# The RG-LRU stage of a two-branch backbone block: own-token projections in plain fp32, the weight split taken from GpSimd, gates of a block behind its own projections

## The chip, the cores and the metric

The program runs on the 8 cores of one Trainium2 chip at once. Every core computes 128 of the 1,024 latent tokens of the output; there is no exchange between cores. The metric is the device time in microseconds of the slowest core.

## The reference, cut to what matters

The block works on 256 context and 1,024 latent tokens of width 1,024. Its first sub-layer makes one input projection and feeds two token mixers: a gated DeltaNet and, what is touched here, a bidirectional RG-LRU:

```python
xc = (seg_dwconv1d(xb, w_conv, n_ctx, LRU_CONV // 2) + b_conv).astype(f32)
xd = to_dirs(xc, xc, n_ctx)                  # forward and backward copy
r = gate(w_rg, b_rg)                         # sigmoid of a block-diagonal product
i = gate(w_ig, b_ig)
log_a = -LRU_C * r * jax.nn.softplus(-lam.astype(f32))[:, None, None]
a = jnp.exp(log_a)
inp = jnp.sqrt(-jnp.expm1(2.0 * log_a)) * (i * xd)
_, h = lax.associative_scan(lambda e, l: (e[0] * l[0], l[0] * e[1] + l[1]), (a, inp), axis=2)
h = from_dirs(h, n_ctx)
return (h * jax.nn.gelu(yb.astype(f32))).astype(out_dtype)
```

`xb` and `yb` are two slices of the input projection `u @ w_in`. Two more slices (`mg`) become the merge gates by a sigmoid.

## The kernel before

The program is a row of stages with a barrier behind each: `norm_and_modulate`, `decay_gates`, `project` (q, k, v, z), `rg_lru`, `deltanet`, `merge_and_ffn`. Channels lie on the 128 partitions, tokens along the free dimension. In `rg_lru` the width of 1,024 is 8 blocks `m` of 128 channels, and each block has four jobs (`JOBS`, kind 0 to 3): the x projection over all tokens that the core needs (`GROUPS`: 396, 396, 264 and 260 columns, 1,316 with the convolution's rims), the y projection, and two merge gates, each of the last three over the core's own 256 tokens (`OWN`).

The input `u` is kept as two parts in the rounded format fp32r, `u_hi + u_lo`. Each weight block of 128 x 1,024 is loaded raw by SyncE (three raw slots), and GpSimd makes `hi` (L516) and `lo = raw - hi` (L518) of it (`split_weight`, four slots). `dense` (L899 to L912) then does three products for each of the eight k tiles, hi*hi, lo*hi and hi*lo: 24 per group. GpSimd also multiplies the input gates `ig` by `xc` (`products`, L885).

TensorE's order in block m is: job 0, job 1, the gates of block m-1, job 2, job 3. The gate products are plain fp32: for each of 4 gate tiles 512, 512 and 256 columns, 12 chunks through four PSUM banks (L921); the profile shows two instructions for each plain fp32 product. ScalarE evacuates them with a sigmoid into `r` (two directions) and `ig` (L1056), makes `a` (L1061), a tanh (L1065), and the square root `q` (L1070). The evacuation of kind 1 and the gates wait on `y_step`, that is for VectorE's last step of an earlier block:

```python
if g == 0:
    wait(e, y_step, 2 * m - 1)
```

VectorE's order in block m is: `convolve(m)` (16 operations, L962 and L965), then of block m-1 `direction` (two mask multiplies, L973) and `scans`: squares (L979), add-and-multiply (L983), `ig*q` (L988), the forward scan over 1,280 columns (L990), the backward scan in eight pieces, each started from the one before (L998), `y` from both (L1002, L1005). The scans write into `r`.

## Time and profile before

| | us |
|---|---|
| median of the runs before (2223.76 and 2226.87) | 2225.32 |
| the profiled execution, its own time | 2226.78 |
| its span on the slowest core (core 1) | 2225.0 |
| spans of the eight cores | 2205.0 to 2225.0 |
| RG-LRU stage in it, first instruction to last `y` | 650.3 to 1089.3 |

Core 1 over the whole span: TensorE busy 75%, VectorE 62%, GpSimd 45%, ScalarE 41%; the mean granted clock of TensorE is 0.852. Times in the rows are microseconds from the start of the span on core 1. PE is TensorE's products, PEld its weight loads, DVE is VectorE, ACT ScalarE, POOL GpSimd, SP SyncE; a q behind a name is that engine's queue. The duration of a product contains the time that it takes to drain, so a steady rate is read from the distance of two starts. L12 is line 12 of the kernel.

### The profile page before, as it was taken

What the parts mean: (1) busy time and instruction counts of PE and PEld (TensorE: products, weight loads), DVE (VectorE), ACT (ScalarE), POOL (GpSimd) and SP (SyncE); (2) the same over time, 40 slices, a digit from 0 to 9 for tenths busy, and PEclk for the clock granted to TensorE, in tenths of its full rate; (3) what the DMA queues carried; (4) which work ended last, traced back from release to release, by engine and by line L of the source; (5) the groups of instructions that cost most, each with busy time, mean ns of one, the idle gap of its engine ahead of it and who ended that gap; (6) DMA issues with size and microseconds to landing.
All of it is one profiled execution on the core that took longest, in us unless ns stands there. A gap on an engine that the chain in (4) does not pass through costs nothing. (4 is left out here: it accounts for less than half of the span.)

```text
span 2225.0 us, 27216 instructions; the slowest of 8 cores (2205.0 to 2225.0 us)
## 1 busy us (share of the span) xinstructions
PE 1661.9 (75%) x10350; PEld 1469.8 (66%) x10350; DVE 1378.1 (62%) x2001; ACT 901.2 (41%) x1501; POOL 993.7 (45%) x613
## 2 busy tenths in 40 slices
PE   7787777777849666666168898988888587777776
PEld 3447766666749555554067887887887586676775
DVE  1542445555427888888435665656656474988886
ACT  3311333333333444444335455554454236333333
POOL 0106444444327666663145655555556132444443
PEclk9888788888879877777569999999999788988887
DMA  8733212221123111110223002002000262455452
GB/s 258 223 109 104 74 68 70 78 79 60 41 102 95 48 48 48 52 39 8 59 88 95 15 13 96 15 20 89 13 15 1 73 217 89 150 153 161 151 162 66
DMA packets 68192, 186.03 MB, mean 84 GB/s; under 512 B 10544, under 2 KB 33200, under 8 KB 64864
## 3 DMA queue, kind: packets, MB, share of 16 engines
q1 hardware_dynamic: 57696, 158.05, 23.3%
q10 hardware_dynamic: 10368, 26.25, 3.2%
q8 instruction: 84, 1.38, 0.3%
q14 instruction: 44, 0.36, 0.1%
HBM read 162.69 MB, written 21.58 MB: 83 GB/s over the span
## 5 line engine op out<-in xcount | busy, mean ns | idle before, releaser
L1306 POOL TENSOR_TENSOR d_am<-d_at,d_level 128x512 fp32r<-128x512 f32 (+1 forms) x224 | 257.4, 1164 | 313.8 <-PE d_ps_x L1398 179.7
L1871 POOL TENSOR_TENSOR m_w_lo<-m_raw,m_w_hi 128x1024 fp32r<-128x1024 f32 x76 | 185.0, 2450 | 252.9 <-ACT m_w_hi L1866 252.7
L1552 DVE TENSOR_TENSOR d_tt<-d_tt,d_ps_x 128x512 fp32r<-128x512 f32 (+1 forms) x192 | 123.8, 651 | 174.6 <-PE d_ps_x L1407 173.3
L619 PE MATMUL p_ps_d<-u_hi,p_w_hi 128*128 128x396 f32 (+3 forms) x640 | 204.6, 320 | 11.5 <-POOL p_w_lo L518 11.5
L619 PE MATMUL p_ps_d<-u_hi,p_w_lo 128*128 128x396 f32 (+3 forms) x640 | 202.4, 316 | 0.0
L619 PE MATMUL p_ps_d<-u_lo,p_w_hi 128*128 128x396 f32 (+3 forms) x640 | 202.0, 316 | 0.0
L1714 ACT ACTIVATE d_ut<-d_ps_u 128x512 fp32r<-128x512 f32 (+1 forms) x192 | 107.6, 572 | 185.2 <-PE d_ps_u L1412 178.4
L921 PE MATMUL l_ps_g<-l_xc,l_wg 128*128 128x512 f32 (+1 forms) x192 | 87.9, 617 | 117.3 <-ACT l_r L1056 117.3
L1709 ACT ACTIVATE d_xs<-d_ps_x 128x512 fp32r<-128x512 f32 (+1 forms) x224 | 125.0, 574 | 117.4 <-PE d_ps_x L1398 96.9
L909 PE MATMUL l_ps_d<-u_hi,l_w_hi 128*128 128x256 f32 (+3 forms) x448 | 142.4, 318 | 20.2 <-POOL l_w_lo L518 17.9
L1407 PE MATMUL d_ps_x<-d_xs,d_ut 128*128 128x256 f32 x720 | 125.1, 299 | 38.6 <-ACT d_xs L1709 37.7
L921 PEld LDWEIGHTS l_ps_g<-l_xc,l_wg 128*128 128x128 f32 x192 | 42.6, 229 | 160.4 <-ACT l_r L1056 130.5
L516 POOL TENSOR_TENSOR l_w_hi<-l_raw,consts 128x1024 fp32r<-128x1024 f32 x32 | 93.8, 2931 | 116.0 <-PE l_ps_d L909 109.2
L909 PE MATMUL l_ps_d<-u_hi,l_w_lo 128*128 128x256 f32 (+3 forms) x448 | 141.1, 315 | 0.0
L909 PE MATMUL l_ps_d<-u_lo,l_w_hi 128*128 128x256 f32 (+3 forms) x448 | 140.6, 314 | 0.0
L516 POOL TENSOR_TENSOR p_w_hi<-p_raw,consts 128x1024 fp32r<-128x1024 f32 x32 | 92.0, 2874 | 105.7 <-DMA p_raw<-in_w_in 87.6
L1407 PEld LDWEIGHTS d_ps_x<-d_xs,d_ut 128*128 128x128 f32 x720 | 102.6, 200 | 52.6 <-ACT d_xs L1709 52.0
L619 PEld LDWEIGHTS p_ps_d<-u_hi,p_w_hi 128*128 128x128 f32 x640 | 127.4, 199 | 11.8 <-POOL p_w_lo L518 11.6
L1866 ACT ACTIVATE m_w_hi<-m_raw 128x1024 fp32r<-128x1024 f32 x120 | 122.8, 1048 | 26.3 <-DMA m_raw<-in_w_merge 19.7
L2087 DVE SCALAR_TENSOR_TENSOR m_cacc<-m_img,par,m_cacc 128x128 f32<-128x128 f32 x224 | 130.3, 648 | 0.0
L675 DVE TENSOR_SCALAR p_cv<-p_pad,par 128x1313 f32<-128x1313 f32 x16 | 27.6, 1726 | 164.2 <-ACT p_pad L749 164.2
L619 PEld LDWEIGHTS p_ps_d<-u_hi,p_w_lo 128*128 128x128 f32 x640 | 127.6, 199 | 0.2
(330 smaller groups left out, 4948.5 us busy)
## 6 DMA issues: line engine op xcount, KB each, us to landing
m_raw<-in_w_up SPq DMA_DIRECT2D x64, 512.0 KB, 3.6
p_raw<-in_w_in SPq DMA_DIRECT2D x32, 512.0 KB, 3.6
l_raw<-in_w_in SPq DMA_DIRECT2D x32, 512.0 KB, 3.6
m_raw<-in_w_down SPq DMA_DIRECT2D x32, 512.0 KB, 3.6
a_ada_w<-in_w_ada SPq DMA_DIRECT2D x14, 1024.0 KB, 10.0
m_raw<-in_w_merge SPq DMA_DIRECT2D x24, 512.0 KB, 4.9
g_ada_w<-in_w_ada SPq DMA_DIRECT2D x10, 1024.0 KB, 9.1
d_rbt<-decay_scratch SPq DMA_DIRECT2D x60, 128.0 KB, 3.9
```

The lines of the kernel that those rows point to most:

```text
L516: e.tensor_tensor(w.hi[:, slot], w.raw[:, raw], sh.ones.unsqueeze(1).broadcast_to([P, KT, P]), ALU.mult).then_inc(w.hi_ok[slot], 1)
L619: mm = e.matmul(ps_d[no % 3][:, 0:width], wt[:, slot, k, :], u[:, k, c0:c0 + width], start=(i == 0), stop=(i == 3 * KT - 1))
L909: mm = e.matmul(ps_d[no % 4][:, 0:width], wt[:, slot, k, :], u[:, k, c0:c0 + width], start=(i == 0), stop=(i == 3 * KT - 1))
L921: e.matmul(ps_g[n % 4][:, 0:tn], wg[:, m % 2, g], xc[:, m % 2, t0:t0 + tn], start=True, stop=True).then_inc(gate_ps, 1)
L1306: e.tensor_tensor(by_two(am[half][:, l % 2], n), by_two(at[half], n), spread(level_mask[:, s:s + n // 2, l, :]), ALU.mult).then_inc(am_ok[ ...
L1407: mm = e.matmul(of4(ps_x[half])[:, x:wide(x, n)], ut[half][:, x], xs[half][:, x:wide(x, n)], start=True, stop=True)
L1552: e.tensor_tensor(tt[half][:, 0:n], tt[half][:, 0:n].bitcast(F32), of4(ps_x[half])[:, 0:n], ALU.add).then_inc(tt_ok[half], 1)
L1709: e.activation(xs[half][:, 0:n], of4(ps_x[half])[:, 0:n], ACT.Copy).then_inc(xs_ok[half], 1)
L1714: e.activation(ut[half][:, 0:n], of4(ps_u[half])[:, 0:n], ACT.Copy).then_inc(ut_ok[half], 1)
L1866: e.activation(w.hi[:, slot], w.raw[:, slot], ACT.Copy).then_inc(w.hi_ok[slot], 1)
L1871: e.tensor_tensor(w.lo[:, slot], w.raw[:, slot], w.hi[:, slot].bitcast(F32), ALU.subtract).then_inc(w.lo_ok[slot], 1)
L2087: e.scalar_tensor_tensor(out=acc, in0=src, scalar=wt, in1=acc, op0=ALU.mult, op1=ALU.add).then_inc(tap, 1)
```

## The change

Only `rg_lru` changes.

- The three own-token jobs (kinds 1 to 3) use the raw weight block and `u_own`, a plain fp32 sum of `u_hi` and `u_lo` over the own tokens, in one plain fp32 product per k tile: 8 instead of 24. Their weights aren't split.
- Job 0 is still split into three products. Its `hi` is now a copy by ScalarE (`high`), its `lo` a subtract by VectorE (`low`), a block ahead, in two slots. There are five raw slots. The first load no longer waits for the memset of `wg`.
- GpSimd keeps the memset alone; `ig*xc` goes to VectorE (`inputs`).
- TensorE's order is job 0, 1, 2, 3, then the gates of the same block m. ScalarE evacuates the gates and computes `a` and the tanh of block m in the same turn, and takes the roots of block m-1 between the second and third evacuation of job 0 of block m.
- VectorE's order is `low(m+1)`, `convolve(m)`, `scans(m-1)`, `direction(m)`, `inputs(m)`.
- The scans write into `q` instead of `r`. ScalarE's gates wait on `m_ok` for `r` and on `h_ok` (the end of the scans of block m-1) for `ig`; `decays` waits on `h_ok` too.

```diff
     with ExitStack() as ctx:
         sb = lambda n, s, d=F32: ctx.enter_context(nc.sbuf_tensor(n, s, d))
         sem = sh.sem
-        w = WeightSlots(nc, sh, ctx, "l", 4, 3)
+        RAW, SPLIT = 5, 2
+        raw = sb("l_raw", [P, RAW, KT, P])
+        w_hi, w_lo = sb("l_w_hi", [P, SPLIT, KT, P], F32R), sb("l_w_lo", [P, SPLIT, KT, P], F32R)
+        u_own = sb("l_u_own", [P, KT, OWN])
...
+        loaded = [sem(f"l_loaded{i}") for i in range(RAW)]
+        w_hi_ok, w_lo_ok, own_ok = sem("l_w_hi_ok"), sem("l_w_lo_ok"), sem("l_own_ok")
...
+        def weights_loaded(e, n):
+            e.wait_ge(loaded[n % RAW], 16 * (n // RAW) + 16)
+
         @block.sync
         def _(e):
-            e.dma_start(mask[:], io["lru_mask"]).then_inc(mask_in, 16)
-            e.wait_ge(zero, 1)
             for n, (kind, m) in enumerate(JOBS):
-                w.load(e, n, io["w_in"][BLOCK_OF[kind] + m])
+                if n >= RAW:
+                    before, of = JOBS[n - RAW]
+                    if before == 0:
+                        e.wait_ge(w_lo_ok, of + 1)
+                    else:
+                        e.wait_ge(mm_ok, products_of(n - RAW))
+                e.dma_start(raw[:, n % RAW], io["w_in"][BLOCK_OF[kind] + m]).then_inc(loaded[n % RAW], 16)
+                if n == 0:
+                    e.dma_start(mask[:], io["lru_mask"]).then_inc(mask_in, 16)
                 if kind == 3:
+                    if m == 0:
+                        e.wait_ge(zero, 1)
 
...
         def _(e):
             e.memset(wg[:], 0.0).then_inc(zero, 1)
 
-            def products(m):
-                for d in range(2):
-                    e.wait_ge(gate_ok, GATES * m + 9 + 3 * d)
-                    e.tensor_tensor(ig[:, d], ig[:, d], xc[:, m % 2], ALU.mult).then_inc(ix_ok, 1)
-
-            AHEAD = w.slots - 1
-            for n in range(AHEAD):
-                split_weight(e, sh, w, n, mm_ok, 0)
-            for n, (kind, m) in enumerate(JOBS):
-                if n + AHEAD < len(JOBS):
-                    split_weight(e, sh, w, n + AHEAD, mm_ok, products_of(n + AHEAD - w.slots))
-                if kind == 3 and m:
-                    products(m - 1)
-            products(KT - 1)
-
         @block.tensor
         def _(e):
-            def dense(n):
-                kind, m = JOBS[n]
-                slot = n % w.slots
-                e.wait_ge(w.lo_ok[slot], n // w.slots + 1)
-                for g, (c0, width) in enumerate(GROUPS_OF[kind]):
-                    no = group_no(kind, m, g)
+            def split_dense(m):
+                e.wait_ge(w_lo_ok, m + 1)
+                for g, (c0, width) in enumerate(GROUPS):
+                    no = group_no(0, m, g)
                     wait(e, evac, no - 3)
                     i = 0
                     for k in range(KT):
-                        for wt, u in ((w.hi, sh.u_hi), (w.lo, sh.u_hi), (w.hi, sh.u_lo)):
-                            mm = e.matmul(ps_d[no % 4][:, 0:width], wt[:, slot, k, :], u[:, k, c0:c0 + width],
+                        for wt, u in ((w_hi, sh.u_hi), (w_lo, sh.u_hi), (w_hi, sh.u_lo)):
+                            mm = e.matmul(ps_d[no % 4][:, 0:width], wt[:, m % SPLIT, k, :], u[:, k, c0:c0 + width],
                                           start=(i == 0), stop=(i == 3 * KT - 1))
                             i += 1
...
+            def own_dense(n):
+                kind, m = JOBS[n]
+                no = group_no(kind, m)
+                weights_loaded(e, n)
+                if n == 1:
+                    e.wait_ge(own_ok, 1)
+                wait(e, evac, no - 3)
+                for k in range(KT):
+                    mm = e.matmul(ps_d[no % 4][:, 0:OWN], raw[:, n % RAW, k], u_own[:, k], start=(k == 0), stop=(k == KT - 1))
+                mm.then_inc(mm_ok, 1)
 
...
                         n += 1
 
             for n, (kind, m) in enumerate(JOBS):
-                dense(n)
-                if kind == 1 and m:
-                    gates(m - 1)
-            gates(KT - 1)
+                if kind == 0:
+                    split_dense(m)
+                else:
+                    own_dense(n)
+                if kind == 3:
+                    gates(m)
 
         @block.vector
         def _(e):
+            def low(m):
+                e.wait_ge(w_hi_ok, m + 1)
+                e.tensor_tensor(w_lo[:, m % SPLIT], raw[:, 4 * m % RAW], w_hi[:, m % SPLIT].bitcast(F32), ALU.subtract).then_inc(w_lo_ok, 1)
+
+            low(0)
+            own = slice(OWN_TOK, OWN_TOK + OWN)
+            e.tensor_tensor(u_own[:], sh.u_hi[:, :, own].bitcast(F32), sh.u_lo[:, :, own].bitcast(F32), ALU.add).then_inc(own_ok, 1)
 
...
-            def scans(m):
+            def inputs(m):
+                for d in range(2):
+                    e.wait_ge(gate_ok, GATES * m + 9 + 3 * d)
+                    e.tensor_tensor(ig[:, d], ig[:, d], xc[:, m % 2], ALU.mult).then_inc(ix_ok, 1)
                 for d in range(2):
 
...
                     e.wait_ge(th_ok, m * 2 + d + 1)
                     e.scalar_tensor_tensor(out=q[:, d], in0=q[:, d], scalar=1.0, in1=r[:, d], op0=ALU.add,
                                            op1=ALU.mult).then_inc(m_ok, 1)
+
+            def scans(m):
                 for d in range(2):
                     e.wait_ge(sq_ok, m * 2 + d + 1)
                     e.wait_ge(ix_ok, m * 2 + d + 1)
                     e.tensor_tensor(ig[:, d], ig[:, d], q[:, d], ALU.mult).then_inc(in_ok, 1)
                 e.wait_ge(in_ok, m * 2 + 2)
-                e.tensor_tensor_scan(r[:, 0], a[:, 0], ig[:, 0], 0.0, ALU.mult, ALU.add).then_inc(h_ok, 1)
+                e.tensor_tensor_scan(q[:, 0], a[:, 0], ig[:, 0], 0.0, ALU.mult, ALU.add).then_inc(h_ok, 1)
 
...
                     if i:
                         e.wait_ge(h_ok, m * 9 + i + 1)
-                    before = r[:, 1, parts[i - 1][0]:parts[i - 1][0] + 1] if i else 0.0
-                    e.tensor_tensor_scan(back(r), back(a), back(ig), before, ALU.mult, ALU.add).then_inc(h_ok, 1)
+                    before = q[:, 1, parts[i - 1][0]:parts[i - 1][0] + 1] if i else 0.0
+                    e.tensor_tensor_scan(back(q), back(a), back(ig), before, ALU.mult, ALU.add).then_inc(h_ok, 1)
                 e.wait_ge(h_ok, m * 9 + 9)
 
                 wait(e, y_out[m % 2], 16 * (m // 2))
-                e.tensor_tensor(y[:, m % 2], r[:, 0, OWN_C:T], r[:, 1, OWN_C:T], ALU.add).then_inc(y_step, 1)
+                e.tensor_tensor(y[:, m % 2], q[:, 0, OWN_C:T], q[:, 1, OWN_C:T], ALU.add).then_inc(y_step, 1)
                 e.wait_ge(y_step, m * 2 + 1)
                 e.wait_ge(evac, group_no(1, m) + 1)
                 e.tensor_tensor(y[:, m % 2], y[:, m % 2], gy[:, m % 2], ALU.mult).then_inc(y_step, 1)
 
             e.wait_ge(mask_in, 16)
             for m in range(KT):
+                if m + 1 < KT:
+                    low(m + 1)
                 convolve(m)
                 if m:
-                    direction(m - 1)
                     scans(m - 1)
-            direction(KT - 1)
+                direction(m)
+                inputs(m)
             scans(KT - 1)
 
         @block.scalar
         def _(e):
+            def high(m):
+                weights_loaded(e, 4 * m)
+                if m >= SPLIT:
+                    e.wait_ge(mm_ok, products_of(4 * (m - SPLIT)))
+                e.activation(w_hi[:, m % SPLIT], raw[:, 4 * m % RAW], ACT.Copy).then_inc(w_hi_ok, 1)
+
+            high(0)
...
             e.activation(lam[:, 3], lam[:, 2], ACT.Ln).then_inc(lam_s, 1)
             e.wait_ge(lam_v, 9)
 
-            def evacuate(kind, m):
+            def evacuate(kind, m, groups=(0, 1, 2, 3)):
                 for g, (c0, width) in enumerate(GROUPS_OF[kind]):
+                    if g not in groups:
+                        continue
                     no = group_no(kind, m, g)
                     e.wait_ge(mm_ok, no + 1)
...
                     col = (P_B_RG, P_B_IG)[g // 2] + d * KT + m
                     if g == 0:
 
-                        wait(e, y_step, 2 * m - 1)
+                        wait(e, m_ok, 2 * m)
+                    if g == 2:
+
+                        wait(e, h_ok, 9 * m)
                     for t0, tn in GATE_COLS:
                         e.wait_ge(gate_ps, GATES * m + n + 1)
                         e.activation(dst[:, d, t0:t0 + tn], ps_g[n % 4][:, 0:tn], ACT.Sigmoid, bias=sh.par[:, col:col + 1]).then_inc(gate_ok, 1)
                         n += 1
+
+            def decays(m):
+                wait(e, h_ok, 9 * m)
                 for d in range(2):
                     e.wait_ge(r_ok, m * 2 + d + 1)
                     c = d * KT + m
...
                 e.dma_start(sh.y_lru_d[m], y[:, m % 2]).then_inc(y_out[m % 2], 16)
 
             for m in range(KT):
-                evacuate(0, m)
+                evacuate(0, m, (0, 1))
+                if m:
+                    roots(m - 1)
+                evacuate(0, m, (2, 3))
                 if m >= 2:
                     store(m - 2)
-                evacuate(1, m)
-                if m:
-                    gates(m - 1)
-                evacuate(2, m)
-                evacuate(3, m)
-                if m:
-                    roots(m - 1)
-            gates(KT - 1)
+                if m + 1 < KT:
+                    high(m + 1)
+                for kind in (1, 2, 3):
+                    evacuate(kind, m)
+                gates(m)
+                decays(m)
             store(KT - 2)
             roots(KT - 1)
             store(KT - 1)
```

## Rows read from the trace of the kernel before

**Rows 1.** Stretches view, one turn: busy us and count by engine, granted clock
```profile
791.00:845.00 54.00, 35.55 (x194) 30.13 (x193) 47.32 (x36) 23.73 (x31) 34.60 (x11) 0.79 0.17 49
```

**Rows 2.** Timeline of VectorE, a middle turn: start us, us, engine, line, tiles
```profile
813.81 1.83 DVE L962 TENSOR_SCALAR l_xc<-l_pad,par 128x256 f32<-128x256 f32 x4
...
821.11 1.82 DVE L973 TENSOR_TENSOR l_r<-l_r,l_mask 128x768 f32<-128x768 f32 x2
...
844.45 7.28 DVE L988 TENSOR_TENSOR l_i<-l_i,l_q 128x1280 f32<-128x1280 f32 x2
851.76 4.85 DVE L990 TENSOR_TENSOR_SCAN l_r<-l_a,l_i 128x1280 f32<-128x1280 f32 x1
...
867.83 1.83 DVE L962 TENSOR_SCALAR l_xc<-l_pad,par 128x256 f32<-128x256 f32 x4
```

**Rows 3.** Timeline of VectorE, last turn, GpSimd idle
```profile
1075.34 2.88 DVE L983 SCALAR_TENSOR_TENSOR l_q<-l_q,l_r 128x1280 f32<-128x1280 f32 x2
1078.15 2.89 DVE L988 TENSOR_TENSOR l_i<-l_i,l_q 128x1280 f32<-128x1280 f32 x2
1081.08 2.82 DVE L990 TENSOR_TENSOR_SCAN l_r<-l_a,l_i 128x1280 f32<-128x1280 f32 x1
...
1084.53 3.87 DVE L998 TENSOR_TENSOR_SCAN l_r<-l_a,l_r,l_i 128x128 f32<-128x128 f32 x7
...
1088.89 0.42 DVE L1005 TENSOR_TENSOR l_y<-l_y,l_gy 128x256 f32<-128x256 f32 x1
```

**Rows 4.** Who waited for whom, 660 to 1092 us: total, times, longest
```profile
PE l_ps_g L921 <- ACT l_r L1056: 117.3, 7, 18.5
```

**Rows 5.** Source view of L1871, VectorE: minimum, median, maximum in ns
```profile
L1871 DVE TENSOR_TENSOR m_w_lo<-m_raw,m_w_hi x44: 1208/1225/3355, 1769.6 to 2190.4; 128x1024 fp32r<-128x1024 f32 x44
```

**Rows 6.** Groups by form, ScalarE, 640 to 1090 us: busy us, mean ns | idle
```profile
L1056 ACT ACTIVATE l_i<-l_ps_g,par 128x512 f32<-128x512 f32 x32 | 22.1, 690 | 13.1 <-PE l_ps_g L921 13.1
...
L1061 ACT ACTIVATE l_a<-l_r,l_lam 128x1280 f32<-128x1280 f32 x16 | 21.0, 1359 | 1.9 <-DVE l_r L973 1.8
...
L1070 ACT ACTIVATE l_q<-l_q 128x1280 f32<-128x1280 f32 x16 | 20.3, 1274 | 35.4 <-DVE l_q L983 35.2
...
L1034 ACT ACTIVATE l_pad<-l_ps_d 128x260 f32<-128x260 f32 x8 | 3.2, 394 | 7.2 <-PE l_ps_d L909 7.2
```

**Rows 7.** Page, costliest groups: the same copy in the merge stage
```profile
L1866 ACT ACTIVATE m_w_hi<-m_raw 128x1024 fp32r<-128x1024 f32 x120 | 122.8, 1048 | 26.3 <-DMA m_raw<-in_w_merge 19.7
```

**Rows 8.** Timeline of TensorE: start of the stage, gate block, a wait
```profile
663.60 0.53 PE L909 MATMUL l_ps_d<-u_lo,l_w_hi 128*128 128x396 f32 x1
663.93 0.53 PE L909 MATMUL l_ps_d<-u_hi,l_w_hi 128*128 128x396 f32 x1
...
669.24 0.34 PE L909 MATMUL l_ps_d<-u_hi,l_w_hi 128*128 128x396 f32 x1
...
674.08 0.28 PE L909 MATMUL l_ps_d<-u_hi,l_w_hi 128*128 128x264 f32 x1
...
675.04 0.28 PE L909 MATMUL l_ps_d<-u_lo,l_w_hi 128*128 128x264 f32 x1
...
708.16 8.76 PE L921 MATMUL l_ps_g<-l_xc,l_wg 128*128 128x512 f32 x24
...
738.91 0.36 PE L909 MATMUL l_ps_d<-u_hi,l_w_hi 128*128 128x256 f32 x1 [1.82 <-ACT l_pad L1034]
```

**Rows 9.** Stretches view at three levels of the clock (PEclk)
```profile
676.00:688.00 12.00, 12.00 (x93) 12.00 (x92) 6.90 (x5) 4.21 (x6) 8.24 (x5) 0.81 0.27 74
692.00:740.00 48.00, 45.62 (x288) 41.23 (x287) 45.84 (x34) 24.96 (x34) 38.01 (x14) 1.00 0.25 75
740.00:744.00 4.00, 4.00 (x19) 3.74 (x19) 4.00 (x2) 0.00 (x0) 4.00 (x2) 0.57 0.04 4
```

**Rows 10.** Timeline of GpSimd, its first split
```profile
657.97 2.34 POOL L516 TENSOR_TENSOR l_w_hi<-l_raw,consts 128x1024 fp32r<-128x1024 f32 x1 [6.76 <-DMA l_raw<-in_w_in]
```

## The prediction

> **What bounds the kernel now.** I first asked for one turn of the RG-LRU stage as a stretch, to see which engine is full. In the 54 us shown [rows 1] VectorE is busy 47.3, TensorE 35.6, GpSimd 34.6 and ScalarE 23.7: VectorE is the one to follow. Its timeline [rows 2] shows that a turn takes 54.0 us (from one start of the convolution to the next, 813.81 to 867.83) and what fills it: two multiplies over 1280 columns take 7.28, the forward scan 4.85. The last turn is the control [rows 3]: GpSimd has no work left there, and the same two multiplies take 2.89, the scan 2.82, seven pieces of the backward scan 3.87. So the same instructions cost 1.7 to 2.5 times as much while GpSimd works. Next I read who waits for whom [rows 4]: TensorE stands 117.3 us in all before the gate products, because ScalarE can't take the next block's gates until `y` of the block before has been formed (the wait on `y_step` at L1053). The stage is a loop over VectorE, slowed by GpSimd's reads, and TensorE idles half-clocked inside it.
>
> **The change, part by part.** I build the turn after the change from durations without GpSimd, then ask which loop closes last.
>
> *VectorE.* It loses GpSimd's interference on everything and gains per turn one subtract `low` (1.21, the shortest of that form on VectorE [rows 5]) and the two multiplies by `xc` (2.9, same form as the two in rows 3). Per turn: `low` 1.2, convolution 7.3 (GpSimd is idle there already [rows 2]), mask 1.8, `ig*xc` 2.9, squares 2.9 (same form), add-and-multiply 2.9, `ig*q` 2.9, scans 7.35, `y` 0.85 [rows 2, 3]: 30.1 us, not the bound any more.
>
> *ScalarE.* Twelve gate sigmoids (eight at 0.69, four at about 0.48: 7.4), two exponentials and two tanh at 1.36 (5.4), two roots (2.5), four evacuations of 0.4 to 0.5 (1.8), the new `high` of 1.05 (the same copy in the merge stage), three small ones (1.3), four table loads instead of five (1.28 each): some 24.6 us [rows 6, 7]. Not the bound.
>
> *TensorE.* The split product of the x projection stays: 24 products for each of four groups. Steps at full clock are 0.179 for 396 columns (27 steps from 669.24 to 674.08) and 0.12 for 264 (8 steps to 675.04) [rows 8], so 24 x (2 x 0.179 + 2 x 0.12) = 14.3 us. The three own-token products become plain fp32. The trace has no dense fp32 product of 256 columns; the nearest row is the gate block, plain fp32 too: 24 instructions over 5,120 columns in 8.6 us [rows 8], 1.67 ns a column, so 0.43 for 256 columns and 24 x 0.43 = 10.3 per turn. The split form took 24 x 3 x 0.12 = 8.6, so this part alone costs 1.7 us of TensorE per turn. Bounds for it: 8.6 (no dearer than now) and 20.5 (all of it at half clock); I take 10.3, as the gate block is the same kind of instruction. With the gates 8.6 the turn holds 33.2 us of TensorE at full clock.
>
> *The loop.* Call h the moment at which the backward scan of block m-1 ends. ScalarE may then overwrite `ig` with block m's gates (the new wait on `h_ok`). TensorE had run four chunks ahead into its four banks and waits with chunks 10 and 11; queued behind them is the split product of block m+1, and behind that the evacuations, `high`, `low` (VectorE takes `low` ahead of the convolution), the convolution and the scans of block m. In time:
> chunks 10 and 11: 0.9 for ScalarE to free a bank, 0.85 + 0.43 to multiply, 2.2;
> split product 14.3;
> drain and hop 0.3, last evacuation 0.4, store issue and hop 0.4 (hops are my estimate from the small gaps between such rows);
> `high` 1.05 [rows 7], `low` 1.25 with its hop [rows 5];
> convolution 7.4 with its hop [rows 2];
> `ig*q` 2.95, scans 7.35 [rows 3].
> Sum 37.6 us. What lies beside it: after h, ScalarE needs 3.8 for the six `ig` gates, a table load 1.3, exponentials and tanh 5.4, VectorE ends `m_ok` at about h+12.3 and the roots end at h+13.7, before the split product's last two groups arrive (h+14 to h+17). So `direction`, `inputs`, `decays` and `roots` cost nothing; if the split product were shorter than about 11 us they would be next. The own products (h+16.5 to h+27) and six `r` gates run beside `low`, convolution and scans; their cover is thin, some 3 us. The loads on SyncE: five raw slots, each load waits for a product or a `low` that ended more than 10 us earlier, and the gate weights' DMAs wait on gates long done. They take a few us to land and are needed no sooner than 20 us later: zero, and the bound on both sides is small.
>
> *The clock.* At the start of the stage steps of 396 columns take 0.33 until about 668 (the level of 1.2 GHz), 0.179 from 669 to 674 [rows 8]. The granted clock is 0.81 from 676 to 688, 1.00 from 692 to 740 and 0.57 over the next 4 us [rows 9], which follow a wait of 1.82 us at 738.91 [rows 8]. In the new loop TensorE stands 3 to 4 us at each h (chunk 9 ends near h-3). So I expect one short stretch at 1.2 GHz per turn, as at 740 (4 us at a mean of 0.57 are 3.4 us at 0.5): 3.4 us that do 1.7 us of work, +1.7. At the start 0.81 set in some 7 us after the clock had risen; so it would cover the last 4 us of the split product, +0.8 (bounds 0 and 2.0, the whole split product at 0.81: 16.3). Turn: 37.6 + 1.7 + 0.8 = 40.1 us; bounds 37.6 and 42.
>
> *Start.* The first load no longer waits for GpSimd's memset, and the split is 1.05 + 1.21 on ScalarE and VectorE instead of 2 x 2.35 on GpSimd after 657.97 [rows 8, 10]. TensorE starts near 659.7 instead of 662.78. Split product 17.5 (cold start), 1.8 + 1.2 + 7.4 to the end of the first convolution (687.6), own products to 689.2, gates to 697.8, second split product to 712.1, and 21.1 (the loop from the evacuation on) to the first h at 733.2.
>
> *End.* Six turns later the last block has h+12.3 for `inputs`, two roots and two `ig*q` until h+15.2, scans 7.35, `y` 0.85: h+23.4.
>
> **The sum.** 733.2 + 6 x 40.1 + 23.4 = 997.2, against 1089.3 for the last `y` now [rows 3]: 92.1 us less. What follows the stage is unchanged. The profiled execution took 2226.8, so 2134.7; the median of the runs is 1.5 lower: 2133. A change of 2% is 44 us, about what a measurement of this kernel can tell from none.
>
> A rule that speaks against the change: the Trainium skill, "TensorE: Matmul & The Clock Gate", section Seeing it yourself, says that a die with three or more cores in dense products is held at 13/16 of the clock while the load lasts. The trace differs: 0.81 from 676 to 688, then 1.00 for 48 us in which TensorE was busy almost throughout [rows 9]. By the rule every product of the new turn runs at 0.81, the third rival below.
>
> **The rivals.**
> 1. *TensorE never drops its clock.* For it: the stand is short, and 48 us at 1.00 have been seen [rows 9]. Against: a wait of 1.82 us was enough at 740. Loop 37.6: 15 us less, 2118.
> 2. *The whole split product runs at half clock.* Steps of 0.33 for 396 columns [rows 8] and 0.22 for 264 make it 26.4, the turn 49.7, end at 1054.8, gain 34.5: 2191. For it: TensorE wakes only after some 5 us at the start of the stage. Against: the stand is a few us, not the 18 of now.
> 3. *TensorE becomes the bound at 0.81.* 33.2 us of work become 39.4 (split 16.3, own 12.6, gates 10.5), and with one cold stretch 1.7 and the 0.9 at h each turn is 42: 997.2 + 11.4 + 1.5 for the two ends, 2146. For it: thin cover of the own products. The rule of the Trainium skill quoted above would bring it about.
> 4. *Slower.* One mechanism, in the own products and gates: with plain fp32 the TensorE stays at 1.2 GHz for the whole turn, so its work is 26.4 + 20.5 + 17.1 = 64 us a turn. Eight turns are 512; the end is near 1193, 104 us later: 2329. It decides once the mean clock falls under about 0.61 (33.2/0.61 = 54). Against: the dense stretches reach 1.00 under the same load.
> 5. *The change doesn't do what it says:* VectorE's long durations are not GpSimd's doing. Then its turn is some 57 us plus waits, around 2260. Rows 3 against rows 2 speak nearly alone here: same code, only GpSimd idle.
>
> **How the numbers follow.** Forecast (turn 38.5 to 41.5) 0.52, rival 1 0.15, rival 3 0.20, rival 2 0.06, rivals 4 and 5 together 0.03, and 0.04 for something between rival 3 and 2. The time is that of the forecast, 2133. Range: rival 1 at 2118 less 3 for the ends, rival 3 at 2146 plus 12 for waits that I have not seen: 2115 to 2158. Faster by over 2% (under 2181): all but rivals 2, 4, 5: 0.91; within 2%: 0.06; slower 0.03.
>
> **What would show it.** In the profile after: VectorE's multiplies over 1280 columns near 1.45 each and the forward scan 2.82 in every turn; a turn of 38 to 42 us; VectorE waiting for `high` before `low`, some 5 to 7 us per turn, its largest wait; TensorE's waits for ScalarE's gates down from 117 to some 25 us; own products at 0.43 per 256 columns; the first product near 659.7. The prediction is wrong if TensorE shows 0.5 through the split product, if own products cost clearly more than the gate block per column, or if the loop closes over something I set at nothing (a load, the roots).

## The result, and the profile after

| | before | after |
|---|---|---|
| median, us | 2227.2 (10 runs) | 2111.9 (11 runs) |
| profiled execution, us | 2226.8 | 2110.6 |
| span of its slowest core (core 1 in both), us | 2225.0 | 2108.7 |
| TensorE / VectorE / ScalarE / GpSimd busy, us | 1661.9 / 1378.1 / 901.2 / 993.7 | 1667.3 / 1265.1 / 896.6 / 737.6 |

The ratio to the kernel before is 0.946, 95% interval 0.943 to 0.950: 5.4% faster. 2133 had been forecast, with a range of 2115 to 2158: the kernel became faster, as forecast, and the time lies 3 us below the range, 21 below the forecast. (The table's medians are of all executions; ratios, and the medians of the experiments below, leave out executions in which the cores of a die ran at a lower clock throughout and took longer.)

One turn of the stage on core 1, from one `y` to the next, and two such turns later. Columns as in [rows 1]: the stretch, its length, busy time and count of TensorE, its weight loads, VectorE, ScalarE and GpSimd, granted clock, DMA share, GB/s.

```profile
732.73:769.83 37.10, 36.37 (x169) 29.48 (x168) 29.48 (x38) 23.27 (x30) 0.00 (x0) 0.92 0.24 71
806.80:843.80 37.00, 36.30 (x169) 29.38 (x168) 29.48 (x38) 23.26 (x30) 0.00 (x0) 0.92 0.23 72
```

54.0 us have become 37.0. VectorE needs 29.5 of them (30.1 forecast), TensorE is busy for 36.3. VectorE's timeline of that turn answers to [rows 2, 3]: start, duration, line, tiles, and in brackets the idle time before and what ended it.

```profile
732.73 0.42 DVE L1026 TENSOR_TENSOR l_y<-l_q 128x256 f32<-128x256 f32 x1
...
735.27 2.89 DVE L997 TENSOR_TENSOR l_i<-l_i,l_xc 128x1280 f32<-128x1280 f32 x2
...
751.12 1.23 DVE L946 TENSOR_TENSOR l_w_lo<-l_raw,l_w_hi 128x1024 fp32r<-128x1024 f32 x1 [6.83 <-ACT l_w_hi L1048]
...
759.57 2.88 DVE L1012 TENSOR_TENSOR l_i<-l_i,l_q 128x1280 f32<-128x1280 f32 x2
762.49 2.82 DVE L1014 TENSOR_TENSOR_SCAN l_q<-l_a,l_i 128x1280 f32<-128x1280 f32 x1
...
765.93 3.87 DVE L1022 TENSOR_TENSOR_SCAN l_q<-l_a,l_q,l_i 128x128 f32<-128x128 f32 x7
769.83 0.42 DVE L1026 TENSOR_TENSOR l_y<-l_q 128x256 f32<-128x256 f32 x1
...
975.74 0.42 DVE L1026 TENSOR_TENSOR l_y<-l_q 128x256 f32<-128x256 f32 x1
```

Every multiply over 1280 columns is at its 1.45, the scan at 2.82, and the largest wait of VectorE is the one for `high`. The last `y` ends at 976.6 (1089.3 before, 997.2 forecast).

The clock round the end of the backward scan (732.73 is the forecast's h) on core 1, then TensorE's timeline there:

```profile
728.00:732.00 4.00, 4.00 (x11) 2.07 (x10) 3.75 (x9) 1.27 (x3) 0.00 (x0) 0.81 0.15 54
732.00:736.00 4.00, 3.27 (x12) 1.94 (x11) 3.93 (x6) 3.25 (x7) 0.00 (x0) 0.90 0.00 0
736.00:740.00 4.00, 4.00 (x24) 4.00 (x23) 3.56 (x3) 3.99 (x4) 0.00 (x0) 1.00 0.00 0
```
```profile
713.75 10.07 PE L921 MATMUL l_ps_d<-l_u_own,l_raw 128*128 128x256 f32 x42
723.64 9.10 PE L931 MATMUL l_ps_g<-l_xc,l_wg 128*128 128x512 f32 x20
733.47 1.69 PE L931 MATMUL l_ps_g<-l_xc,l_wg 128*128 128x512 f32 x4 [0.73 <-ACT l_i L1094]
```

No 1.2 GHz anywhere in this turn. One stretch at 0.81 of some 15 us (719 to 734) lies over the own products and gates, and the split product (from 735) runs at 1.00. TensorE stands 0.73 us before chunks 10 and 11, where 3 to 4 had been forecast.

But the profiled core is not all eight. The same places on core 2 of the same execution, two consecutive turns: the four instructions of chunks 10 and 11, then the clock behind the first.

```profile
725.36 2.93 PE L931 MATMUL l_ps_g<-l_xc,l_wg 128*128 128x512 f32 x4 [3.19 <-ACT l_i L1094]
...
765.30 1.56 PE L931 MATMUL l_ps_g<-l_xc,l_wg 128*128 128x512 f32 x4 [1.06 <-ACT l_i L1094]
```
```profile
724.00:726.00 2.00, 0.64 (x1) 0.50 (x2) 1.93 (x4) 1.38 (x3) 0.00 (x0) 0.57 0.00 0
726.00:728.00 2.00, 2.00 (x5) 1.01 (x3) 2.00 (x3) 1.36 (x3) 0.00 (x0) 0.50 0.00 0
728.00:730.00 2.00, 2.00 (x7) 1.92 (x6) 1.81 (x2) 1.82 (x3) 0.00 (x0) 0.50 0.00 0
```

After a stand of 3.19 us the chunks take 2.93 instead of 1.56, the clock is at its lower level, and the turn is 39.9 us; after a stand of 1.06 it is 37.0. So the forecast's stretch at 1.2 GHz exists, on some cores in some turns. The experiments were to say when.

### The profile page after: what moved, and what is told of

Its sections match the earlier page's. It is cut to its first block and busy times, and to the rows that moved or that the text cites. A ratio compares the mean times of both kernels' runs of the same rounds, so it can differ in the third digit from the quotient of the medians.

```text
span 2108.7 us, 26769 instructions; the slowest of 8 cores (2080.9 to 2108.7 us)
## 1 busy us (share of the span) xinstructions
PE 1667.3 (79%) x10158; PEld 1464.7 (69%) x10158; DVE 1265.1 (60%) x2026; ACT 896.6 (43%) x1501; POOL 737.6 (35%) x533
## 5 line engine op out<-in xcount | busy, mean ns | idle before, releaser
L619 PEld LDWEIGHTS p_ps_d<-u_lo,p_w_hi 128*128 128x128 f32 x640 | 127.4, 199 | 0.0
L1440 PE MATMUL d_ps_x<-d_tt,d_am 128*128 128x256 f32 x720 | 121.2, 295 | 7.5 <-DVE d_tt L1594 4.4
L678 DVE SCALAR_TENSOR_TENSOR p_cv<-p_pad,par,p_cv 128x1313 f32<-128x1313 f32 x48 | 117.7, 2452 | 1.7
L1999 PE MATMUL m_ps_g<-m_yd,m_w_hi 128*128 128x256 f32 x512 | 103.1, 292 | 14.0 <-DVE m_yd L2039 10.2
L1440 PEld LDWEIGHTS d_ps_x<-d_tt,d_am 128*128 128x128 f32 x720 | 102.0, 200 | 13.1 <-issue 9.8
L749 ACT ACTIVATE p_pad<-p_ps_d 128x396 f32<-128x396 f32 (+1 forms) x64 | 28.5, 445 | 179.6 <-PE p_ps_d L619 164.2
```

The costliest lines, as they stand in the source:

```text
L619: mm = e.matmul(ps_d[no % 3][:, 0:width], wt[:, slot, k, :], u[:, k, c0:c0 + width], start=(i == 0), stop=(i == 3 * KT - 1))
L678: e.scalar_tensor_tensor(out=cv[:, which], in0=pad[:, which, t:t + CVN], scalar=taps(t, j, h), in1=cv[:, which], op0=ALU.mult, op1=ALU.add ...
L1440: mm = e.matmul(of4(ps_x[half])[:, x:wide(x, n)], am[half][:, l % 2, x], tt[half][:, x:wide(x, n)], start=True, stop=True)
L1999: mm = e.matmul(ps_g[t % 2][:, 0:OWN], wt[:, slot, k], part_of_v[:, k], start=(k == 0 and m == 0), stop=(k == KT - 1 and m == 2))
```

## The experiments

Fourteen runs in four groups, each group on one chip with the kernel before beside it; ratios are to that kernel. The changed kernel itself ran again in the third and the fourth group only, so elsewhere it is compared by ratios from different groups. "Turn" is the distance between two `y`, and a "stand" is the time that TensorE waits at h before chunks 10 and 11.

**Part of the change alone.** Only the own-token products as plain fp32; GpSimd keeps the split and `ig*xc`, and the order is that of before.

```
 @block.gpsimd
+    split(0)
+    for m in range(KT):
+        if m + 1 < KT: split(m + 1)      # w_hi, w_lo on GpSimd
+        if m: products(m - 1)            # ig *= xc on GpSimd
...
```

> The own-token projections in plain fp32, and nothing else of the change: the order of the work is that of the kernel before, and GpSimd still splits the weights of job 0 and multiplies ig by xc. GpSimd's work per turn falls from some 34.6 us to some 13. Theory 1 (VectorE is slowed by GpSimd in proportion to what GpSimd does): the turn without GpSimd would be about 37.5 us, the 34.6 us of GpSimd added 16.5, so 13 add some 6: turn 44, time 2150 to 2175. Theory 2 (the gain comes from the new order): turn still over 50, time over 2190.

Measured: 2120.6, ratio 0.951 (0.944 to 0.959). Two pairs of VectorE's multiplies beside GpSimd's work, from a profiled execution in which the granted clock was 0.81 over the whole turn and TensorE was busy for all of its 39.4 us:

```profile
827.63 3.25 DVE L1019 TENSOR_TENSOR l_q<-l_a 128x1280 f32<-128x1280 f32 x2 [5.53 <-ACT l_a L1115]
...
837.10 7.09 DVE L1030 TENSOR_TENSOR l_i<-l_i,l_q 128x1280 f32<-128x1280 f32 x2 [3.42 <-ACT l_q L1124]
```

Both expectations were too slow. Three of four weight splits fall away with the own-token jobs, and that is already most of GpSimd's work (11.7 us a turn are left of 34.6). The plain fp32 own products alone bring nearly the whole gain, by taking work from GpSimd, and what is left (`ig*q` at 7.09 instead of 2.89) takes 4.2 us more of VectorE a turn.

**The order of before, GpSimd empty.**

```
-                if kind == 3:
-                    gates(m)
+                if kind == 1 and m:
+                    gates(m - 1)
...
```
(and the evacuations, `direction`, `inputs` and the waits of before with it)

> The changed kernel with the order of the kernel before: gates of block m-1 behind the y projection of block m, direction, inputs and scans of block m-1 in one piece, the waits on y_step. GpSimd does nothing but the memset. Theory 1 (GpSimd's interference was nearly all of the loss): read from the last turn of the kernel before, the chain from y to y is 37 us without GpSimd, and low adds at most 1.2: turn 37 to 39, time 2112 to 2130. Theory 2 (the new order gives a large part): turn over 45, time over 2165.

Measured: 2110.0, ratio 0.946 (0.937 to 0.956), the changed kernel's time. A turn on core 7, and its two waits:

```profile
802.10:837.18 35.08, 35.03 (x170) 29.37 (x169) 29.48 (x38) 24.73 (x32) 0.00 (x0) 0.94 0.28 75
```
```profile
804.53 1.23 DVE L947 TENSOR_TENSOR l_w_lo<-l_raw,l_w_hi 128x1024 fp32r<-128x1024 f32 x1 [1.55 <-ACT l_w_hi L1051]
...
826.91 2.89 DVE L1013 TENSOR_TENSOR l_i<-l_i,l_q 128x1280 f32<-128x1280 f32 x2 [3.70 <-ACT l_q L1110]
```

The turn is 2 us shorter than in the changed kernel (VectorE waits 1.55 + 3.70 instead of 6.8), the tail, from the last `y` but one to the last, 7 longer (29.8 against 22.5). So no gain of the new order shows; the interval of this ratio is 1% to both sides, some 20 us.

**`ig*xc` back on GpSimd, in the new order.**

```
 @block.gpsimd
+    for m in range(KT):
+        for d in range(2):
+            e.wait_ge(gate_ok, GATES * m + 9 + 3 * d)
+            e.tensor_tensor(ig[:, d], ig[:, d], xc[:, m % 2], ALU.mult).then_inc(ix_ok, 1)
```

> The changed kernel with the two multiplies of ig by xc on GpSimd again, everything else as changed. They run from about 2 to 10 us after the end of the scans, beside the squares and the add-and-multiply. Theory 1 (the loop goes over the split product of TensorE, and VectorE has some 7 us to spare behind these steps): single multiplies of VectorE show 3 us and more instead of 1.45, but the turn stays at 37 to 38.5 us, time 2110 to 2122. Theory 2 (every us that GpSimd takes from VectorE is paid): turn 41 or more, time over 2140.

Measured: 2114.3, ratio 0.949 (0.939 to 0.958).

```profile
806.49 5.21 DVE L1002 TENSOR_TENSOR l_q<-l_a 128x1280 f32<-128x1280 f32 x2 [3.27 <-ACT l_a L1103]
...
819.27 1.23 DVE L950 TENSOR_TENSOR l_w_lo<-l_raw,l_w_hi 128x1024 fp32r<-128x1024 f32 x1 [4.76 <-ACT l_w_hi L1049]
```

The squares take 5.21 instead of 2.89, and the wait for `high` shrinks from 6.8 to 4.76: the first expectation held. In the turns (37.0 to 37.7 in 32 of the 40 on all cores) contention inside VectorE's slack costs nothing that shows; the tail, without that slack, is 1.5 us longer (23.98 against 22.47).

**Nothing but a busy GpSimd.** The changed kernel, and GpSimd multiplies two constants 24 times a block; nobody waits for it.

```
...
+    for m in range(KT):
+        e.wait_ge(evac, group_no(0, m, 3) + 1)
+        for i in range(24):
+            e.wait_ge(idle_ok, 24 * m + i + 1)
+            e.tensor_tensor(idle[:], sh.consts[:, 0:3], sh.consts[:, 3:6], ALU.mult).then_inc(idle_ok, 1)
```

> The changed kernel with useless work on GpSimd: in each turn 24 multiplies over 384 columns of constants that nobody writes, started when the last group of job 0 is evacuated; some 20 to 30 us of GpSimd per turn, beside convolution and scans. No wait of another engine on it. Theory 1 (GpSimd's reads slow VectorE's two-input instructions): the 1280-column multiplies and scans take 1.7 to 2.5 times as long, the turn goes to 45 to 52 us, the time to 2160 to 2220. Theory 2 (the splits held the kernel before up by their order and waits, not by GpSimd's being busy): turn 37, time as the changed kernel.

Measured: 2238.7, ratio 1.009 (1.005 to 1.012). A turn of 56 us on core 4:

```profile
889.11 14.76 DVE L993 SCALAR_TENSOR_TENSOR l_xc<-l_pad,par,l_xc 128x256 f32<-128x256 f32 x12
903.79 4.48 DVE L1021 TENSOR_TENSOR l_i<-l_i,l_q 128x1280 f32<-128x1280 f32 x2
908.31 3.50 DVE L1023 TENSOR_TENSOR_SCAN l_q<-l_a,l_i 128x1280 f32<-128x1280 f32 x1
...
913.18 6.08 DVE L1031 TENSOR_TENSOR_SCAN l_q<-l_a,l_q,l_i 128x128 f32<-128x128 f32 x7
```

31 us of GpSimd work from which nothing follows give back the whole gain of the change, more than either theory had said, since here it lies over the convolution: 14.76 us instead of 5.63. The 1280-column multiplies (2.24 each) and the scan (3.50) are slowed by less than in the kernel before. The prediction's last rival, that VectorE's long durations are not GpSimd's doing, is ruled out by this.

**The split a block earlier.** `high` and `low` of block m+2 behind block m, out of the loop.

```
-                if m + 1 < KT:
-                    low(m + 1)
+                if m + 2 < KT:
+                    low(m + 2)     # behind inputs(m); high likewise, behind decays(m)
```

> The changed kernel with high and low of the next block taken out of the loop: high(m+2) behind the tanh of block m, low(m+2) behind inputs(m), in VectorE's idle time. Theory 1 (the loop from the end of a scan to the next holds high and low, 2.3 us, and TensorE's own work, 33.2 us at full clock and some 36 with one stretch of 15.2 us at 0.81, is next): turn 36.0 to 36.4 us, 5 to 8 us less than the changed kernel. Theory 2 (TensorE has more room than I reckon): turn 34.8, 14 to 16 us less. Theory 3 (TensorE is the bound already): no change.

Measured: 2099.4, ratio 0.942 (0.936 to 0.948), some 10 us less than the changed kernel by the two ratios, though their intervals overlap. Core 0, which has a 0.81 stretch, and then core 3, which has none:

```profile
795.14:831.06 35.92, 35.92 (x169) 29.38 (x169) 29.48 (x38) 23.34 (x30) 0.00 (x0) 0.92 0.25 74
```
```profile
720.00:755.00 35.00, 33.64 (x168) 28.01 (x168) 29.73 (x39) 23.41 (x31) 0.00 (x0) 1.00 0.26 76
```

On core 0 TensorE is busy for all of the 35.92: it is the bound there, much as the first theory had it. On core 3 the turns are 34.75, as by the second; cores 2, 4 and 5 have the same.

**Less own-token work.** A quarter, then a half of each own projection left out.

```
-                for k in range(KT):
+                for k in range(6):      # second kernel: range(4)
```

> The changed kernel with the own-token products over 6 of the 8 k tiles (a quarter of that projection is left out), which takes 2.6 us of TensorE's work out of each turn. The stand of TensorE at the end of a scan, 0.7 us in the changed kernel, grows to some 3 us, the length that the prediction reckoned with. Theory 1 (the prediction's step: a stand of 3 to 4 us costs a stretch at 1.2 GHz each turn): turns of 39 to 40 us with granted clocks of 0.5 in them, so longer with less work. Theory 2 (such a stand leaves the clock alone, and the loop is the 37.1 us of ScalarE, TensorE's split product and VectorE): turn 37, clock never 0.5. Theory 3 (TensorE was the bound): turn 34.5.

> The same with 4 of the 8 k tiles (half of the own-token projection is left out): 5.1 us less of TensorE's work per turn, the stand at the end of a scan near 5.5 us. Theory 1 of the run before: a stretch at 1.2 GHz in every turn, turn 39 to 42 us. Theory 2: turn 37, unless this longer stand is enough where 3 us weren't; then the clock shows 0.5 here and not there.

Measured: 2105.6, ratio 0.949 (0.946 to 0.951), and 2100.7, ratio 0.946 (0.944 to 0.949). Turns are 36.97 to 36.99 in both (the sixth, without `high` and `low`, is shorter in every run), but 12 of the 40 (the first five on each core) take 38.5 to 39.8 in the first kernel. They follow stands of 3.28; after stands of 1.6 every turn was 37.0. So the turn is the loop, and TensorE's own-token work is not in it. The second kernel has a stretch at 1.2 GHz in each of these turns on every core and pays nothing, since it lies elsewhere. Core 0, the clock, then the gates:

```profile
752.00:754.00 2.00, 1.02 (x2) 0.53 (x3) 2.00 (x3) 0.00 (x0) 0.00 (x0) 0.50 0.82 313
```
```profile
763.81 1.56 PE L931 MATMUL l_ps_g<-l_xc,l_wg 128*128 128x512 f32 x4 [1.26 <-ACT l_i L1094]
```

TensorE stands ahead of the gates, waiting for the convolution; the stretch is over by 758, and the split product starts at 765 at full clock.

**The own jobs as three products in fp32r** (with job 0's weights in all, so its output is not the reference's).

```
-                    mm = e.matmul(ps_d[no % 4][:, 0:OWN], raw[:, n % RAW, k], u_own[:, k], ...)
+                    for u in (sh.u_hi, sh.u_hi, sh.u_lo):
+                        mm = e.matmul(ps_d[no % 4][:, 0:OWN], w_hi[:, m % SPLIT, k, :], u[:, k, OWN_TOK:OWN_TOK + OWN], ...)
...
```

> The changed kernel with the own-token jobs as three fp32r products per k tile, all with the weights of job 0 already split (wrong weights, so that no split is added): 24 products of 256 columns instead of 8 plain fp32. By the rows of the kernel before 24 x 0.12 = 2.9 us a job against 3.4: 1.7 us less TensorE work per turn. Theory 1 (plain fp32 costs four passes, as the gate block): a job takes 2.9 here and 3.4 in the changed kernel, at full clock; turn 37 as the loop doesn't run over it. Theory 2 (plain fp32 costs no more): same length per job.

Measured: 2114.7, ratio 0.953 (0.950 to 0.955). On the length of a job the first theory held: at full clock its products start 0.12 us apart, 2.9 us for 24, against 3.5 for a job of the changed kernel. On the turn it fell: turns of 38.6 to 39.9 with less TensorE work (one of 40.8), 37.0 in only four of the 40. Core 5, TensorE and then the clock:

```profile
758.50 2.60 PE L935 MATMUL l_ps_g<-l_xc,l_wg 128*128 128x512 f32 x4 [3.28 <-ACT l_i L1098]
```
```profile
758.00:760.00 2.00, 1.50 (x2) 0.64 (x3) 1.97 (x4) 1.97 (x4) 0.00 (x0) 0.72 0.00 0
760.00:762.00 2.00, 2.00 (x7) 1.77 (x6) 2.00 (x3) 1.52 (x3) 0.00 (x0) 0.50 0.04 8
```

This is the forecast's clock term, with the stand that it assumed.

**Both early kernels again, on a third chip.** The changed kernel and the early split, unaltered, and the early split with half of the own projections left out.

> The changed kernel once more, unaltered, as the partner of the next one on the same chip. Expected 2105 to 2115 us and turns of 37.0 us on every core, whether the 0.81 stretch shows on that core or not, since the loop and not TensorE bounds it.

> The kernel with the split made a block earlier, unaltered, in more rounds. Theory 1 (`high` and `low` were in series in the loop and are now beside it): 10 to 14 us below the changed kernel on this chip, 2095 to 2103, and a ratio to the kernel before of 0.940 to 0.945. Theory 2 (the 12 us seen so far were the chip's scatter): within 4 us of the changed kernel.

> The kernel with the split made a block earlier, and beside that each own-token product uses only the first four of its eight 128-row chunks (half of the sum is left out, so the output is not the reference's). Theory 1 (with the early split TensorE bounds the turn wherever its clock is 0.81): half of the own products is some 5 us of TensorE work less per turn, so the turn falls from the 35.9 us of core 0 to the loop without `high` and `low`, 34.5 to 35, unless the engine now stands long enough to fall to 1.2 GHz; with that stretch over the split product it is 36 to 37. Time 2090 to 2097. Theory 2 (the loop still bounds it, and 35.9 was the loop): the turn stays within 0.2 us of 35.9 and the time near 2099.

Measured: changed kernel 2110.9, ratio 0.952 (0.950 to 0.954); early split 2085.7, ratio 0.940 (0.939 to 0.941); with half of the own work 2094.2, ratio 0.944 (0.941 to 0.947). Of the first expectation the time held and the turns of 37.0 on every core fell. Six cores of the changed kernel have turns of 38.6 to 39.9 (four of them 37.0 in the first turn), with 27 to 31 us at 1.2 GHz over the six turns; and two have this, core 3:

```profile
731.77:770.88 39.11, 36.57 (x172) 29.98 (x170) 29.48 (x38) 23.37 (x30) 0.00 (x0) 0.93 0.25 68
770.88:810.45 39.57, 38.83 (x166) 31.85 (x167) 29.58 (x38) 23.48 (x30) 0.00 (x0) 0.82 0.23 67
810.45:849.75 39.30, 39.30 (x169) 32.20 (x168) 29.48 (x38) 23.37 (x30) 0.00 (x0) 0.81 0.21 68
```

TensorE at 0.81 and busy for 39.30 of 39.30: what the third rival had reckoned for its work, 39.4 us, here on two cores. The early split has turns of 34.72 to 34.76 on all eight cores at 1.00, core 0:

```profile
783.18:817.93 34.75, 33.64 (x168) 28.01 (x168) 29.48 (x38) 23.04 (x30) 0.00 (x0) 1.00 0.24 77
```

So it gains 25 us on this chip, more than either theory had said. Its loop of six turns takes 208.4 us and that of the changed kernel 231.3 to 233.2; 11 of the difference are the five turns that hold `high` and `low` (34.75 for 37.0), the rest the clock. With half of its own work taken away it was 8 us slower by the medians, though of two executions that lie 10 us apart. Turns of 36.3 appear among the 34.75, after stands of 3.28 us (core 0, where two such turns make up 3.2 us):

```profile
751.13 1.82 PE L931 MATMUL l_ps_g<-l_xc,l_wg 128*128 128x512 f32 x4 [3.28 <-ACT l_i L1095]
...
787.46 1.56 PE L931 MATMUL l_ps_g<-l_xc,l_wg 128*128 128x512 f32 x4 [1.81 <-ACT l_i L1095]
```

**Filling the stand.** Useless TensorE work ahead of the last own-token job, overwritten by the real one.

```
+                if kind == 3:
+                    for k in range(4):      # second kernel: range(KT)
+                        e.matmul(ps_d[no % 4][:, 0:OWN], raw[:, n % RAW, k], u_own[:, k], start=(k == 0), stop=(k == 4 - 1))
                 for k in range(KT):
```

> The changed kernel with useless TensorE work in front of the last own-token job of each block: four of its eight products are formed once more ahead of the real ones and overwritten (the output stays that of the reference). That is 4 x 0.43 = 1.7 us at full clock, 2.1 at 0.81, put where TensorE would otherwise stand waiting for the gates. Theory 1 (where turns of 38.6 to 39.9 are seen, TensorE stood about 3.3 us at the end of the backward scan, fell to 1.2 GHz and paid for it in the split product; where the stand is 0.7 to 2 it stays up): the stand goes from 3.3 to about 1.6, the stretch at 1.2 GHz goes, and turns of 38.6 to 39.9 become 37.0; the kernel is 5 to 12 us faster than the changed one on a chip where those turns are common, within 3 us of it on another; a core that is at 0.81 throughout is TensorE-bound and gets 2.1 us a turn longer. Theory 2 (the stretch at 1.2 GHz is the chip's throttle and has nothing to do with the stand): it comes as often as in the changed kernel, and the time is the same or 2 to 10 us longer.

> The same with all eight products repeated: 3.4 us at full clock, 4.2 at 0.81, as much as the stand. Theory 1: no stretch at 1.2 GHz in any turn, but little slack: 10.3 + 3.4 + 8.6 + 14.3 = 36.6 us of TensorE against a loop of 37.0, so turns of 37.0 to 37.6 at full clock, and 38 to 41 wherever a 0.81 stretch lies in them. Total: between 5 us faster and 15 us slower than the changed kernel. Theory 2: never faster.

> The changed kernel, unaltered, as the partner of the two on this chip. Theory 1: each turn's length goes with the stand before chunks 10 and 11: stand under 2 us, 37.0 to 37.7; stand over 3 us, those two chunks take 2.9 instead of 1.6 us and the turn 38.5 to 40. Theory 2: no such tie.

Measured on a fourth chip: changed kernel 2111.4, ratio 0.951 (0.950 to 0.953); filled by half a job 2100.6, ratio 0.946 (0.944 to 0.948); by a job 2105.2, ratio 0.948 (0.946 to 0.950). The changed kernel on core 0, TensorE and the clock behind it, and then the filled one, core 0:

```profile
759.62 2.93 PE L931 MATMUL l_ps_g<-l_xc,l_wg 128*128 128x512 f32 x4 [3.28 <-ACT l_i L1094]
```
```profile
759.00:761.00 2.00, 1.38 (x2) 0.84 (x3) 1.97 (x4) 2.00 (x4) 0.00 (x0) 0.50 0.00 0
761.00:763.00 2.00, 2.00 (x5) 1.33 (x4) 1.90 (x2) 1.19 (x3) 0.00 (x0) 0.50 0.00 0
...
765.00:767.00 2.00, 2.00 (x11) 2.00 (x10) 1.24 (x1) 2.00 (x3) 0.00 (x0) 0.81 0.00 0
```
```profile
745.99 1.89 PE L922 MATMUL l_ps_d<-l_u_own,l_raw 128*128 128x256 f32 x8
...
760.25 1.56 PE L934 MATMUL l_ps_g<-l_xc,l_wg 128*128 128x512 f32 x4 [1.62 <-ACT l_i L1097]
```
```profile
722.55:759.51 36.96, 35.35 (x176) 29.51 (x176) 29.47 (x38) 23.25 (x30) 0.00 (x0) 1.00 0.23 72
```

1.7 us of work added, the stand halved from 3.28 to 1.62, and every turn of every core (the shorter sixth apart) is 36.96 to 37.00 with the clock at 1.00. With a whole job the turns are the same, and only the tail is 1.7 us longer. On this chip work that nobody uses makes the kernel 11 us faster, as the first theory had it: the long stand is what brings the stretch at 1.2 GHz. One thing that theory did not foresee: on cores 6 and 7 the changed kernel was at 0.81 and TensorE-bound from the third turn on (39.3 us a turn; core 6 is the slowest of that execution), and in the filled kernels this was gone too. Why, no run shows.

## Why the prediction was wrong

What held, with the forecast in brackets: GpSimd's contention was the price (VectorE 29.5 us a turn [30.1], multiplies 1.45, scan 2.82); the loop that closes is gates, split product, `high`, `low`, convolution, scans; `high` is VectorE's largest wait at 6.6 to 6.8 us a turn [5 to 7]; first product 659.7 [near 659.7]; first h 732.7 [733.2] on this core, though 717.5 to 729.1 on the others; tail from h 23.4 [23.4]; own products 10.5 at full clock [10.3].

What failed, over the 24.1 us by which the sum (2134.7) missed the profiled execution (2110.6):

- **The clock term, 6 x 2.5 = 15.0.** The step was "In the new loop TensorE stands 3 to 4 us at each h ... So I expect one short stretch at 1.2 GHz per turn ... +1.7" and then +0.8 for 0.81 over the end of the split product. On the profiled core neither was paid. The stand was 0.73, because the 0.81 stretch lay over own products and gates, work that has slack, and stretched it: TensorE reached h only just ahead. TensorE's waits for ScalarE's gates came to 4.1 us in all, where some 25 had been forecast. The mechanism itself is real. With stands near 3.3 the stretch came and cost 1.6 to 2.9 us a turn (core 2 after, the fp32r kernel, both repeats of the changed one), and taking half of the stand away took it away. The prediction had put 0.81 over the end of the split product and added the two losses up. At one h they exclude one another, since 0.81 ahead of h fills the stand that brings 1.2 GHz. Core 2 of the kernel after shows it in two turns on end: own products at 0.81 and then the stand of 1.06 shown above, own products at 1.00 and a stand of 3.28 here.

```profile
744.12 12.77 PE L921 MATMUL l_ps_d<-l_u_own,l_raw 128*128 128x256 f32 x48
...
781.11 10.52 PE L921 MATMUL l_ps_d<-l_u_own,l_raw 128*128 128x256 f32 x48
...
802.28 2.47 PE L931 MATMUL l_ps_g<-l_xc,l_wg 128*128 128x512 f32 x4 [3.28 <-ACT l_i L1094]
```

Where 0.81 lasts all turn, TensorE's own work is the bound and the turn is 39.3.

- **The loop, 5.1.** Five turns of 37.0 instead of 37.6 are 3.0 (the last evacuation ended at 749.99 and `high` began at 750.03, where 0.4 had been put for the store's issue and a hop; the other steps together were 0.2 shorter), and the last turn has no `high` and `low` in it: 35.5, 2.1 less. That a loop of six has a shorter sixth could have been read from the code.
- **Outside the loop, 4.0.** The first h 0.5 earlier, and what follows the stage some 3.6 us shorter than before on this core (1132.1 against 1135.7). The latter is no effect of the change that can be told from scatter: over the eight cores it took 1115.5 to 1135.7 before and 1114.0 to 1133.1 after.

The range was too narrow at its lower end: its floor, 2118 - 3, was the loop at 37.6 without any clock loss and with the later stages unchanged. The fastest rival, with a chance of 0.15, came nearest. The clock of the profiled core did fall to 0.81 in each turn, but at no price. On the third and fourth chips the same kernel had ratios of 0.952 and 0.951, where the profiled 2226.8 would give 2119; which clock pattern a core gets differs between chips and between cores, and the runs don't say why.

The rule of the Trainium skill ("TensorE: Matmul & The Clock Gate", section Seeing it yourself) that a die with three or more cores in dense products is held at 13/16 while the load lasts had been weighed as the third rival. The level agrees with this case's traces (0.81), the extent does not. In the repeat on the third chip cores 2 and 3 were at 0.81 for some 250 us of the stage, while cores 0 and 1 of the same die had none of it from 650 to 990; and on the same chip with the early split all eight cores were at 1.00 for over 200 us of nearly unbroken products.

The Trainium skill ("SBUF — State Buffer", section Who interferes with whom) has a VectorE instruction with two inputs in SBUF contend with a GpSimd instruction that reads there. Squares at 5.21 (2.89 alone), `ig*q` at 7.09 (2.88) and the twelve two-input steps of the convolution at 14.76 (5.63) beside GpSimd agree.

## What to carry to other kernels

Work moved off an engine can be worth more to its neighbour than to itself: look at the same instruction with the other engine idle, as in the last turn here. When two slow clocks are possible, ask of each where it lies: a stretch over work with slack costs nothing and may even fill the stand that would bring the deeper one, and a stand of some 3 us right ahead of the critical products costs more than it seems. The best version found takes the weight split out of the loop (0.940 on one chip, 0.942 on another); it gains by the shorter loop and, where the changed kernel stood 3.28 us, by the stand of 1.11 that is left.

## What the hardware showed unexpectedly

- In the two repeats of the changed kernel 72 of the 80 stands of over 3 us at h were followed by slow chunks (over 1.75 us for chunks 10 and 11), and none of the 14 of under 2 us; in the filled kernel none of 48, all at 1.5 to 1.7. The tie is not strict: 8 long stands, each at the first h of its core, left the chunks at 1.56, and in the early split with half of the own work 21 of 38 did. What else decides, no run shows. And the wait of 1.82 us in the kernel before [rows 8] was followed by a fall [rows 9]; what set that one apart was not tried.
- The cores of one die need not share the clock: in the repeat on the third chip cores 2 and 3 had 177 us of 0.81 in the six turns of the loop, cores 0 and 1 of the same die none; on the fourth chip cores 6 and 7 had 145 to 147, cores 4 and 5 none.
- More work on TensorE made this kernel faster (0.951 to 0.946, on one chip), and less work did not: own jobs in fp32r gave 0.953, where the changed kernel had 0.946, 0.952 and 0.951 in its three groups of runs; half of the own work away under the early split gave 0.944 instead of 0.940, from two executions.
